# Moving the split-operand buffers behind the constants and raw inputs in SBUF

### Which function is being tuned?

```python
h = rmsnorm(x, norm1_w)
proj = h @ w_in                     # (T, 1024) @ (1024, 3088)
q, k, v, z, xBC, dt_f, dt_b = jnp.split(proj, splits, axis=-1)
q = rmsnorm(q.reshape(bsz, T, ATT_HEADS, ATT_HEAD_DIM), q_norm_w) * (ATT_HEAD_DIM ** -0.5)
k = rmsnorm(k.reshape(bsz, T, ATT_HEADS, ATT_HEAD_DIM), k_norm_w)
...
xBC = jax.nn.silu(depthwise_conv(xBC, conv_w, conv_b))
...
x = x + jnp.concatenate([att, ssm], axis=-1) @ w_out
h2 = rmsnorm(x, norm2_w)
return x + (jax.nn.silu(h2 @ w_gate) * (h2 @ w_up)) @ w_down
```

### Which lines change?

Six declarations are moved within the list of the input projection's SBUF buffers: `w_hi` and `w_lo` go behind `raw`, `dt_hi` and `dt_lo` behind `dt_raw`, `h_hi` and `h_lo` behind `h_f`. Shapes, types, instructions, waits and transfers stay as they are, and so does the sum of the sizes.

```diff
-        w_hi = sb("w_hi", [P, 2, 2 * KD * P], F32R)
-        w_lo = sb("w_lo", [P, 2, 2 * KD * P], F32R)
-        h_hi = sb("h_hi", [P, KD, TB], F32R)
-        h_lo = sb("h_lo", [P, KD, TB], F32R)
-        dt_hi = sb("dt_hi", [P, KD, P], F32R)
-        dt_lo = sb("dt_lo", [P, KD, P], F32R)
         ident = sb("ident", [P, P])
         par_cols = sb("cols", [P, KD, 8])
         qk_rows = sb("qk_rows", [P, 2, HEAD])
         q_gain = sb("q_gain", [P, HEAD])
         eps = sb("eps", [P, 1])
         raw = sb("raw", [P, 2, 2 * KD * P])
+        w_hi = sb("w_hi", [P, 2, 2 * KD * P], F32R)
+        w_lo = sb("w_lo", [P, 2, 2 * KD * P], F32R)
         dt_raw = sb("dt_raw", [P, KD, P])
+        dt_hi = sb("dt_hi", [P, KD, P], F32R)
+        dt_lo = sb("dt_lo", [P, KD, P], F32R)
         x_t = sb("x_t", [P, TT, D_MODEL])
         junk = sb("junk", [P, D_MODEL])
         x_ss = sb("x_ss", [P, TT])
         x_ln = sb("x_ln", [P, TT])
         x_rstd = sb("x_rstd", [P, TT])
         h_f = sb("h_f", [P, KD, TB])
+        h_hi = sb("h_hi", [P, KD, TB], F32R)
+        h_lo = sb("h_lo", [P, KD, TB], F32R)
```

### Where does the old version spend its time?

How to read it: one execution, slowest core, us unless ns; L and a number is a source line. 1 busy time by engine, 2 the same in 40 slices (tenths; PEclk the granted TensorE clock), 3 DMA queues, 4 the chain that set the end, 5 groups by cost and what they waited for, 6 DMA issues and landing times. The chain is left out here.

```text
span 3310.1 us, 47134 instructions
## 1 busy us (share of the span) xinstructions
PE 3079.3 (93%) x15816; PEld 2657.9 (80%) x15816; DVE 1934.6 (58%) x2831; ACT 1384.9 (42%) x2631; POOL 620.6 (19%) x587
## 2 busy tenths in 40 slices
PE   7998989994999688879969999999999998999999
PEld 6877877783989556668858888999999997887887
DVE  3447456463667558945465555766676665455655
ACT  3334334342778447732243222433343333334443
POOL 5453435411111156812210000000000000000000
PEclk9999999996999898989989999999999999999999
DMA  8686858677675122366664444755575556666775
GB/s 274 240 279 229 314 200 320 223 267 145 139 147 106 47 85 83 86 197 218 202 232 142 153 141 142 226 176 171 174 243 176 168 172 222 223 215 233 274 251 208
DMA packets 499889, 640.87 MB, mean 194 GB/s; under 512 B 174512, under 2 KB 299872, under 8 KB 495328
## 3 DMA queue, kind: packets, MB, share of 16 engines
q1 hardware_dynamic: 473280, 533.21, 52.0%
q0 software_dynamic: 23600, 100.80, 8.6%
q10 hardware_dynamic: 2880, 5.24, 0.4%
HBM read 461.93 MB, written 177.75 MB: 193 GB/s over the span
## 5 line engine op out<-in xcount | busy, mean ns | idle before, releaser
L65 PE MATMUL u_acc<-u_h_hi,u_w_hi 128*128 128x384 f32 (+1 forms) x1848 | 653.0, 353 | 22.9 <-DVE u_h_lo L2382 20.0
L66 PE MATMUL u_acc<-u_h_lo,u_w_hi 128*128 128x384 f32 (+1 forms) x1848 | 652.8, 353 | 0.0
L67 PE MATMUL u_acc<-u_h_hi,u_w_lo 128*128 128x384 f32 (+1 forms) x1848 | 652.5, 353 | 0.0
L65 PEld LDWEIGHTS u_acc<-u_h_hi,u_w_hi 128*128 128x128 f32 x1848 | 347.8, 188 | 48.6 <-DVE u_w_lo L2370 24.1
L67 PEld LDWEIGHTS u_acc<-u_h_hi,u_w_lo 128*128 128x128 f32 x1848 | 347.9, 188 | 24.6
L66 PEld LDWEIGHTS u_acc<-u_h_lo,u_w_hi 128*128 128x128 f32 x1848 | 347.7, 188 | 24.0
L2626 ACT CAST d_hi<-d_raw 128x896 fp32r<-128x896 f32 (+1 forms) x231 | 224.2, 979 | 279.8 <-DMA d_raw<-hid_ops 147.9
L460 DVE TENSOR_TENSOR i_w_lo<-i_raw,i_w_hi 128x2048 fp32r<-128x2048 f32 x60 | 156.4, 2607 | 290.4 <-ACT i_w_hi L332 290.3
L65 PE MATMUL d_acc<-d_hi 128*128 128x512 f32 x770 | 302.0, 392 | 16.9 <-DVE d_lo L2647 12.6
L2647 DVE TENSOR_TENSOR d_lo<-d_raw,d_hi 128x896 fp32r<-128x896 f32 (+1 forms) x231 | 252.0, 1132 | 111.4 <-ACT d_hi L2626 105.9
L66 PE MATMUL d_acc<-d_lo,d_hi 128*128 128x512 f32 x770 | 301.6, 392 | 0.0
(11 more groups left out here) (262 smaller groups left out, 5818.9 us busy)
## 6 DMA issues: line engine op xcount, KB each, us to landing
u_w_lo<-w_ops SPq DMA_DIRECT2D x264, 256.0 KB, 3.0
i_raw<-w_in_dram SPq DMA_DIRECT2D x60, 1024.0 KB, 6.6
u_w_raw<-w_ffn_dram SPq DMA_DIRECT2D x198, 256.0 KB, 3.2
d_raw<-wd_ops SPq DMA_DIRECT2D x132, 256.0 KB, 5.5
d_raw<-hid_ops SPq DMA_DIRECT2D x154, 192.0 KB, 6.1
d_raw<-w_down_dram SPq DMA_DIRECT2D x99, 256.0 KB, 5.5
i_ops<-w_ffn_dram POOLq DMA_DIRECT2D x44, 512.0 KB, 6.6
w_ops<-i_ops POOLq DMA_DIRECT2D x22, 1024.0 KB, 6.6
```

The lines of the kernel that those rows point to most:

```text
L65: pe.matmul(out, w_hi, x_hi, start=first, stop=False, skip_group_check=resumed)
L66: pe.matmul(out, w_hi, x_lo, start=False, stop=False, skip_group_check=resumed)
L67: return pe.matmul(out, w_lo, x_hi, start=False, stop=last, skip_group_check=resumed)
```

### What were the times without the change?

| | |
|---|---|
| median of 3 runs | 3312.18 us |
| lowest and highest | 3303.41 and 3312.72 us |
| time of the profiled execution | 3312.18 us |
| span of its trace | 3310.1 us |
| mean granted TensorE clock | 0.965 of full speed |
| PE busy | 3079.3 us (93%) |
| VectorE busy | 1934.6 us (58%) |
| ScalarE busy | 1384.9 us (42%) |
| GpSimd busy | 620.6 us (19%) |

### What happened to the run time?

Slower: a run takes 0.55% more time than it did.

| | before | after |
|---|---|---|
| median | 3309.53 us (20 runs) | 3325.84 us (20 runs) |
| lowest to highest | 3298.64 to 3324.79 us | 3315.59 to 3339.95 us |
| span of the profiled execution | 3310.1 us | 3317.7 us |
| PE busy | 3079.3 us | 3093.0 us |

The ratio is 1.0055, with a 95% interval of 1.0041 to 1.0069: the changed kernel is slower by 0.55%, 18 us on 3309.53 us (0.0055 x 3309.53). Each engine executes the same instructions in the same order in both kernels.

A forecast was written before the change was run, and what follows sets the result against it. The prediction took TensorE to bound the input projection, where the change acts. With only addresses moving, its terms summed to 0 us on the path, so 3312 us, with a range of 3300 to 3342 us leaning upward for the rival.

The forecast's parts named there:

- What bounds the stage: Input projection, first 760 us or so: TensorE bounds it, busy 196.33 us of a steady 200 us.
- the transfers, the cast and the subtraction wouldn't notice: Input projection: transfers keep their packets; cast (1907 ns) and subtraction (2607 ns) show no penalty and don't set the pace.
- the sum is 0: Input projection: only addresses move, nothing is removed, added or reordered, so 0 us on the path, 3312 us.
- The rival: Input projection: streamed reads of w from an odd 32-byte start cost more, 42 us, 3354 us; slower by over 0.3%: 0.33.
- the full price: Input projection: each matmul streaming w_hi or w_lo costs 0.02 us more, 1920 x 0.022 = 42 us, so 3354 us.
- a part of it: Input projection: a tenth to a third of the 42 us for streamed reads of w, 3316 to 3326 us.
- price of 22 ns: Extra per matmul streaming w, after attention's 0.25 us from a matmul on kb to the next start, against 0.23 us here.
- count of 1920 matmuls: Input projection: matmuls that stream w_hi or w_lo, 640 on each of three lines, against 960 that stream h.

### Why the prediction missed the slowdown

**The main cause.** The change puts the two operands of each matmul of the input projection at starts that no longer agree within 256 bytes, and each such matmul then takes longer. The operands are the split weights w, the split tokens h and dt, the split weights of the last 128 columns; one is stationary, the other streamed past it. In the kernel before, their starts in a partition differ by multiples of 256 bytes. The 4-byte buffer `eps` makes the next start 32 bytes past a multiple of 64, and three 16-byte buffers in front of `h_f` bring it back; with the split operands spread between them, w_hi starts at 34464 and h_hi at 116480, a multiple of 256 and 96 bytes apart. A step, the distance between the starts of a 512-column matmul and of the next one, then takes 233.9 ns instead of 227.0 on average. The stage has 3000 such steps; 2919 of them were under 0.3 us (full clock, no wait) in the profile of the changed kernel: 2919 x 6.9 ns = 20.1 us, where the medians differ by 16.3 us and the ratio says 18 us (interval 14 to 23 us). With the changed order kept and h moved on by 416 bytes, so that all three agree within 256 bytes again, the step was 226.9 ns and the ratio to the kernel before 0.9982 (0.9957 to 1.0007). With the old order kept and only h moved by 32 bytes, the step was 233.3 ns and the ratio 1.0049.

**What bounds the stage: right.** The prediction said that TensorE sets the pace there. It did, and so 7 ns a matmul became time: between 60 and 260 us, 857 instead of 868 matmuls started, at an unchanged busy time of 196 us.

**That the transfers, the cast and the subtraction wouldn't notice: right.** The cast and the subtraction that split a loaded slot of weights took 1908 and 2576 ns (1907 and 2607 before), and a slot's transfer landed a median of 6.9 us after its issue (6.6 before); none of them sets the pace.

**That the sum is 0: wrong, and this is the step that failed.** The prediction compared each buffer's own start with a multiple of 64, found raw already off it without a penalty that it could read, and took a neutral move as the likeliest case, at 3312 us and with a chance of 0.55. It never looked at the starts of the two operands of one matmul against each other, and so put at nothing a term that measured 6.9 ns a step, 16 to 18 us in all. The two lists of addresses would have shown that something changed, though not its price: all differences between the two operands of a matmul were multiples of 512 bytes before, and none was a multiple even of 256 after.

**The rival: right way, wrong mechanism, and its two factors off in opposite directions.** The prediction gave a slowdown a chance of 0.33, with 3354 us for the full price and 3316 to 3326 us for a part of it; the kernel took 3325.84 us, inside the range of 3300 to 3342 us. Its mechanism was that a streamed operand at an odd 32-byte start costs more. That is false: with w, h and dt all at the odd start the step was 226.9 ns and the ratio 0.9996. Its price of 22 ns, from a matmul of attention with strided keys, was three times the measured 7 ns. (It took all of attention's buffers to start 32 bytes past a multiple of 64; the queries and keys do, some small ones don't.) Its count of 1920 matmuls was too low, since the 960 that stream h over w and the 120 that stream h over dt slowed down too (233.5 and 233.3 ns): 3000 in all. That the measured time lies in the range, and even within its 3316 to 3326 us, is luck: a share of a false price on a count that was too low.

**Why the two profiled executions differ by only 7.6 us.** The first matmul of attention starts 6.9 us later in the changed kernel. The rows of that line, before and then after (minimum, median, maximum ns, first and last start):

```profile
L1116 PE MATMUL a_ps_q<-a_ident,a_q_raw x160: 272/273/475, 795.4 to 1071.2; 128*128 128x128 f32 x160
```

```profile
L1116 PE MATMUL a_ps_q<-a_ident,a_q_raw x160: 272/273/476, 802.3 to 1078.4; 128*128 128x128 f32 x160
```

The last minus the first start of the projection's products grew from 741.6 to 751.5 us, by 9.9 us. The steps at full clock alone would have made it 20.1 us longer. In the execution of the kernel before, 97 steps of 0.3 to 0.6 us were counted against 71 after; at the lower level of the clock, 1.2 GHz, steps lie 0.43 us apart in this stage, 0.2 us more than at 2.4 GHz, so this takes about 5 us back; and the distances over 0.6 us were 5.4 us shorter in sum. How often the clock falls varies from one execution to the next (71 to 108 such steps in the eight profiled kernels), so one pair of profiles can't size this effect. Over the eight profiled kernels attention starts at 787.3 us on average where the starts agree and at 804.1 us where they don't, 16.8 us apart (four each), near the 16.3 us of the medians.

**The two reads of a matmul.** The Trainium skill, page "TensorE: Matmul & The Clock Gate", section "Step-by-step: what each phase is for", says that TensorE reads the streamed operand and the weights through two independent ports, so that loading the next weights takes no SBUF read bandwidth from the matmul under way. By that the start of one against the other shouldn't matter. Here it did, 227 against 233 to 234 ns, with the weight load itself unchanged (median 188 ns in both traces); the measurement decides. Whether the weight load is what the stream meets is not shown. The Trainium skill, page "SBUF — State Buffer", section "Operand start alignment", says that an operand may start at any multiple of its element size, and calls that a matter of legality, not of speed. The traces agree with the distinction: every one of these starts is legal, and some cost 3% of a step.

**What stays open.** The runs show which addresses cost, not where in the chip the two reads meet, or whether it is they that do. Stationary and streamed operand alternate in one engine, and nothing here tells whether it is the fetch of the weights against the stream under way or something else in the pair. With w and dt put back at multiples of 64 bytes in the changed order, a step cost only 2.4 ns more where w was streamed (229.5 ns) and over 6 ns where h was (233.4 ns). The two are not the same distance: counted as streamed minus stationary they are 64 and 192 bytes, and 64 is the one cheaper distance of the seven measured. Why it is cheaper, and whether it would be with h streamed, is not shown. A remainder that repeats every 256 bytes rests on the distances 0, 32, 64, 96, 128, 160, 192 and 224, each in one or two roles, on one execution with 256, and on float32r operands with 512 columns alone. That 128 bytes is not enough rests on the 120 matmuls with dt (232.1 ns).

### What carries over to other kernels?

Where TensorE bounds a stage with float32r matmuls of 512 columns, the only case measured here, give the streamed and the stationary operand of each matmul the same start within 256 bytes of a partition: declare the large operands together and first, with sizes that are multiples of 256 bytes, and put the 4- and 16-byte constants behind them. Reordering declarations is not a neutral edit; print the addresses of both orders and compare the operands with each other, not each with a power of two. A loss of 3% per matmul hardly shows in waits or in the busy share (196.49 against 196.33 us in 200), but in the median duration of one matmul or in the number started in equal windows.

### What did the runs show of the hardware that was not expected?

- A 512-column float32r matmul step at full clock took 226.7 to 227.1 ns when the two operands' starts agreed within 256 bytes, and 232.1 to 234.2 ns when the streamed one started 32, 96, 128, 160, 192 or 224 bytes past such an address. At 64 bytes past it was 229.5 ns.
- The absolute start didn't matter: with all operands 32 bytes past a multiple of 64 the step was 226.9 ns, and 227.0 ns with all at multiples of 64.
- Which operand moves doesn't matter, only the distance: h 32 bytes further than w gave 233.3 ns a step at two different pairs of starts. At 32 bytes the sign doesn't matter either (233.3 ns with the streamed operand at the higher or at the lower remainder), but at 64 it does: 229.5 ns with the streamed operand 64 bytes further on, 233.4 ns with it 64 bytes short (192 within 256).
